# Gating a tile ahead of the next tile's taps, and splitting the attention weights early, in a hybrid attention and SSD layer

## The diff under test

Five edits. (1) `gate_first`: for tiles of blocks 1 to 3, ACT does `conv_tanh(n - 1)` ahead of `conv_in(n)` and DVE does `conv_gate(n - 1)` ahead of `conv_taps(n)`. (2) In `own_steps` of DVE the take of t = 4 stands ahead of `g_matrix`. (3) The 18 weights of k, v, q and gate (`PRE`) are split during blocks 1 and 2, one every second tile: SP loads the raw weight four tiles ahead, ACT and POOL split it (`pre_high`, `pre_low`) in two slots of their own, SP stores both parts to `w_parts`; the attention stage loads them already split. (4) In `rope_in` the `next_split` goes behind the two activations. (5) `rotate_low(1)` goes ahead of the four additions into kz.

```diff
+def gate_first(n):
+    return TILES[n][1] >= 1
...
+PRE = [("k",), ("v",)] + [(kind, kv, j) for kv in range(KV) for kind in ("q", "gate") for j in range(4)]
+PRE_AT = {18 + 2 * i: i for i in range(len(PRE))}
+PRE_SLOTS = 2
...
 def ready_split(l):
     key = LOADS[l]
-    return key[0] == "x" and key[1] > 0 and key[2:] in KEPT
+    return key in PRE or key[0] == "x" and key[1] > 0 and key[2:] in KEPT
...
+        pre_raw = place("pre_raw", [P, PRE_SLOTS, KT * P], at=o_a + 16 * K)
+        pre_lo = place("pre_lo", [P, PRE_SLOTS, KT * P], F32R, at=o_a + 16 * K)
+        pre_hi = place("pre_hi", [P, PRE_SLOTS, KT * P], F32R)
...
+            def pre_load(i):
+                s = i % PRE_SLOTS
+                if i >= PRE_SLOTS:
+                    sp.wait_ge(*pre_stored[s].at(2 * (i // PRE_SLOTS)))
+                sp.dma_start(pre_raw[:, s, :], w_tiles[WTILE[PRE[i]]]).then_inc(*pre_landed[s].done())
+
+            def pre_store(i):
+                s = i % PRE_SLOTS
+                sp.wait_ge(*prelo_ready.at(i + 1))
+                for part, of in enumerate((pre_hi, pre_lo)):
+                    sp.dma_start(w_parts[len(KEPT) + i, part], of[:, s, :].bitcast(F32)).then_inc(*pre_stored[s].done())
...
+                if key[0] == "x":
+                    if TILE[key] - 4 in PRE_AT:
+                        pre_load(PRE_AT[TILE[key] - 4])
+                    if TILE[key] - 7 in PRE_AT:
+                        pre_store(PRE_AT[TILE[key] - 7])
...
+            def pre_high(i):
+                s = i % PRE_SLOTS
+                act.wait_ge(*pre_landed[s].at(i // PRE_SLOTS + 1))
+                act.activation(pre_hi[:, s, :], pre_raw[:, s, :], ACT.Copy).then_inc(*prehi_ready.done())
...
+                    former = n and not (b == LAST and g and t == 0)
+                    if former and gate_first(n):
+                        conv_tanh(TILES[n - 1])
                     conv_in(key)
-                    if n and not (b == LAST and g and t == 0):
+                    if former and not gate_first(n):
                         conv_tanh(TILES[n - 1])
                     next_split(key)
+                    if n - 1 in PRE_AT:
+                        pre_high(PRE_AT[n - 1])
...
                 conv_gate(tiles[3])
+                take(tiles[2])
                 g_matrix(s)
-                take(tiles[2])
                 take(tiles[3])
...
-                    if n == 1:
-                        conv_gate(TILES[0])
+                    former = n and not (b == LAST and g and t == 0)
+                    if former and (n == 1 or gate_first(n)):
+                        conv_gate(TILES[n - 1])
                     if b and t == 0:
                         edges(b, g)
                     conv_taps(key)
-                    if n > 1 and not (b == LAST and g and t == 0):
+                    if former and not (n == 1 or gate_first(n)):
                         conv_gate(TILES[n - 1])
...
+            def pre_low(i):
+                s = i % PRE_SLOTS
+                pool.wait_ge(*prehi_ready.at(i + 1))
+                pool.tensor_tensor(pre_lo[:, s, :], pre_raw[:, s, :], pre_hi[:, s, :].bitcast(F32), ALU.subtract
+                                   ).then_inc(*prelo_ready.done())
...
                     next_split(key)
+                    if TILE[key] - 1 in PRE_AT:
+                        pre_low(PRE_AT[TILE[key] - 1])
```

More of the change, by code:

```diff
@@ L156, with kept @@
 KEPT = {key[2:]: n for n, key in enumerate(k for k in LOADS if k[0] == "x" and k[1] == 0)}
+PRE = [("k",), ("v",)] + [(kind, kv, j) for kv in range(KV) for kind in ("q", "gate") for j in range(4)]
+PRE_AT = {18 + 2 * i: i for i in range(len(PRE))}
+PRE_SLOTS = 2
 def ready_split(l):
     key = LOADS[l]
-    return key[0] == "x" and key[1] > 0 and key[2:] in KEPT
+    return key in PRE or key[0] == "x" and key[1] > 0 and key[2:] in KEPT
+def kept(l):
+    return len(KEPT) + PRE.index(LOADS[l]) if LOADS[l] in PRE else KEPT[LOADS[l][2:]]
 SPLITS = [l for l in range(NL) if not ready_split(l)]
@@ L345, in program @@
         cs_dram = nc.dram_tensor("cs_dram", [NH, OWN], F32, kind="Internal").ap()
-        w_parts = nc.dram_tensor("w_parts", [len(KEPT), 2, P, KT * P], F32, kind="Internal").ap()
+        w_parts = nc.dram_tensor("w_parts", [len(KEPT) + len(PRE), 2, P, KT * P], F32, kind="Internal").ap()
         def par(name, n=None, m=None):
@@ L405, in program @@
         w_landed = [Signal(f"w_landed{n}", 16) for n in range(SLOTS)]
+        prehi_ready, prelo_ready = Signal("prehi_ready"), Signal("prelo_ready")
+        pre_landed = [Signal(f"pre_landed{n}", 16) for n in range(PRE_SLOTS)]
+        pre_stored = [Signal(f"pre_stored{n}", 16) for n in range(PRE_SLOTS)]
         w_stored = [Signal(f"w_stored{n}", 16) for n in range(SLOTS)]
@@ L492, in load @@
                 if ready_split(l):
-                    first = LOAD[("x", 0) + LOADS[l][2:]]
-                    sp.wait_ge(*w_stored[first % SLOTS].at(stores_of_slot(first)))
+                    if LOADS[l] in PRE:
+                        i = PRE.index(LOADS[l])
+                        sp.wait_ge(*pre_stored[i % PRE_SLOTS].at(2 * (i // PRE_SLOTS) + 2))
+                    else:
+                        first = LOAD[("x", 0) + LOADS[l][2:]]
+                        sp.wait_ge(*w_stored[first % SLOTS].at(stores_of_slot(first)))
                     for part, to in enumerate((w_hi, w_lo)):
-                        sp.dma_start(to[:, l % SLOTS, :].bitcast(F32), w_parts[KEPT[LOADS[l][2:]], part]
+                        sp.dma_start(to[:, l % SLOTS, :].bitcast(F32), w_parts[kept(l), part]
                                      ).then_inc(*w_landed[l % SLOTS].done())
@@ L1033, in finish_hi @@
                     act.wait_ge(*unit_filled.at(UNIT[("br", g - 1, KT - 1)] + 1))
+                else:
+                    for s in range(PRE_SLOTS):
+                        act.wait_ge(*pre_stored[s].at(len(PRE)))
                 for t in range(4):
@@ L1143, in rope_in @@
                 bank = filled(key)[:, cols]
-                next_split(key)
                 act.wait_ge(*ra_ready.at(r - 1))
@@ L1150, in rope_in @@
                 act.activation(rf_hi[:, cols], rf[:, r % 2, cols], ACT.Copy).then_inc(*rfhi_ready.done())
+                next_split(key)
             act.wait_ge(*g_ready.at(OT * GROUPS))
@@ L1675, in _ @@
             rotate_b(0)
+            rotate_low(1)
             for kv in range(KV):
@@ L1681, in _ @@
             ins.then_inc(*rot_ready.done())
-            rotate_low(1)
             dve.wait_ge(*vz_ready.at(2))
```

## What the kernel has to compute

```python
h = standardize(x) * (1.0 + scale[:, None, :]) + shift[:, None, :]
q, k, v, g_attn, z, xbc, dt_raw, g_merge = split_columns(h @ w_in, IN_WIDTHS)
# branch A: partial rotary on q, k; sliding-window attention with sinks; times silu(g_attn)
y_attn = sliding_window_sink_attention(q, k, v, sinks) * jax.nn.silu(g_attn)
# branch B: xbc = silu(causal depthwise conv, 4 taps); chunked scan; times silu(z); grouped RMS norm
y_ssd = mamba2_ssd_branch(z, xbc, dt_raw, conv_w, conv_b, dt_bias, a_log, d_skip, norm_w)
g_a, g_s = jnp.split(jax.nn.sigmoid(g_merge + b_merge), N_BRANCHES, axis=-1)
out = (g_a * (y_attn @ w_br_attn) + g_s * (y_ssd @ w_br_ssd)) @ w_out
return standardize(ALPHA * x + gate[:, None, :] * out) * ln_g + ln_b
```

## Baseline

| | us |
|---|---|
| median of 3 runs | 974.09 |
| lowest, highest | 971.44, 989.55 |
| the profiled execution: its time | 970.84 |
| its span on the slowest core (core 0) | 969.0 |
| spans of the eight cores | 961.9 to 969.0 |

### Its profile

The page is one execution under the profiler, slowest core; times in us unless marked ns, Lnnn a source line. Parts: engine busy times, 40 slices in busy tenths (PEclk is TensorE's granted clock), DMA queues, the critical chain, the costliest instruction groups (busy, mean ns, idle before and its releaser), DMA issues.

```text
span 969.0 us, 13282 instructions; the slowest of 8 cores (961.9 to 969.0 us)
## 1 busy us (share of the span) xinstructions
PE 887.5 (92%) x4888; PEld 747.6 (77%) x4888; DVE 608.2 (63%) x1164; ACT 387.5 (40%) x711; POOL 374.3 (39%) x211
## 2 busy tenths in 40 slices
PE   0378999999999999999999997998898899999995
PEld 0357787777787787787788895796787689998995
DVE  5867875576765676666577525565566565646744
ACT  2446744441332332333334433323314336655551
POOL 2644865400012100021003842441451478676772
PEclk9999999999999999999999999899899899999998
DMA  8799865795543674453445572463463235444461
GB/s 277 240 312 337 258 215 184 212 302 176 174 139 117 185 240 147 137 171 101 145 155 158 167 236 92 135 207 94 129 217 110 90 125 183 151 150 156 127 215 47
DMA packets 53008, 169.87 MB, mean 175 GB/s; under 512 B 5040, under 2 KB 14544, under 8 KB 51408
## 3 DMA queue, kind: packets, MB, share of 16 engines
q1 hardware_dynamic: 44576, 164.80, 53.9%
q10 hardware_dynamic: 8368, 4.23, 1.9%
HBM read 146.96 MB, written 22.05 MB: 174 GB/s over the span
## 4 chain that ended last, share of the span: by engine, by line
PE 79%; DVE 8%; POOL 4%; DMA 4%; issue 2%; ACT 2%; SPq 1%; DVEq 0%; ACTq 0%; POOLq 0%
PE ubank L589 20%; PE ubank L591 20%; PE ubank L590 20%; PE bank_o L658 5%; PE bank_x L644 3%; DMA w_raw<-w_tiles 3%; POOL w_lo L1849 3%; PE ubank L688 2%; PE ubank L690 2%; PE ubank L689 2%; DVE conv L1416 1%; DVE th L1288 1%; PE bank_y L559 1%; PE bank_y L756 1%; DMA xn<-x 1%
## 5 line engine op out<-in xcount | busy, mean ns | idle before, releaser
L589 PE MATMUL ubank<-h_hi,w_hi 128*128 128x512 f32 (+3 forms) x944 | 353.3, 374 | 20.3 <-DVE conv L1451 19.2
L1849 POOL TENSOR_TENSOR w_lo<-w_raw,w_hi 128x1024 fp32r<-128x1024 f32 x106 | 253.3, 2399 | 286.2 <-ACT w_hi L915 286.1
L591 PE MATMUL ubank<-h_hi,w_lo 128*128 128x512 f32 (+3 forms) x944 | 341.7, 362 | 0.0
L590 PE MATMUL ubank<-h_lo,w_hi 128*128 128x512 f32 (+3 forms) x944 | 341.5, 362 | 0.0
L589 PEld LDWEIGHTS ubank<-h_hi,w_hi 128*128 128x128 f32 x944 | 182.0, 193 | 49.3 <-DVE conv L1451 20.6
L590 PEld LDWEIGHTS ubank<-h_lo,w_hi 128*128 128x128 f32 x944 | 182.4, 193 | 27.0 <-issue 2.6
L591 PEld LDWEIGHTS ubank<-h_hi,w_lo 128*128 128x128 f32 x944 | 181.7, 193 | 27.4
L1416 DVE SCALAR_TENSOR_TENSOR conv<-ubank,prm,conv 128x509 f32<-128x509 f32 (+2 forms) x192 | 143.8, 749 | 37.0 <-ACT hist L1062 30.7
L1057 ACT ACTIVATE conv<-ubank,prm 128x512 f32<-128x512 f32 x64 | 49.8, 777 | 286.4 <-PE ubank L591 286.4
L915 ACT ACTIVATE w_hi<-w_raw 128x1024 fp32r<-128x1024 f32 x106 | 110.9, 1054 | 32.5 <-PE ubank L591 21.4
L1858 POOL TENSOR_TENSOR h_lo<-hf,h_hi 128x512 fp32r<-128x512 f32 x28 | 37.8, 1349 | 178.5 <-DVE h_hi L1271 178.5
(11 more groups left out here) (237 smaller groups left out, 1303.3 us busy)
## 6 DMA issues: line engine op xcount, KB each, us to landing
w_raw<-w_tiles SPq DMA_DIRECT2D x106, 512.0 KB, 3.7
w_hi<-w_parts SPq DMA_DIRECT2D x60, 512.0 KB, 4.7
w_lo<-w_parts SPq DMA_DIRECT2D x60, 512.0 KB, 5.7
ada_w<-w_ada SPq DMA_DIRECT2D x12, 1024.0 KB, 17.4
w_parts<-w_hi SPq DMA_DIRECT2D x20, 512.0 KB, 3.8
w_parts<-w_lo SPq DMA_DIRECT2D x20, 512.0 KB, 5.5
xn<-x SPq DMA_DIRECT2D x4, 2048.0 KB, 16.5
csb<-cs_dram ACTq DMA_DIRECT2D x8, 512.0 KB, 6.1
```

The costliest lines, as they stand in the source:

```text
L589: pe.matmul(out_ap, a_hi, m_hi, start=first, stop=False)
L590: pe.matmul(out_ap, a_hi, m_lo, start=False, stop=False)
L591: return pe.matmul(out_ap, a_lo, m_hi, start=False, stop=last)
L1849: pool.tensor_tensor(w_lo[:, l % SLOTS, 0:n], w_raw[:, l % SLOTS, 0:n], w_hi[:, l % SLOTS, 0:n].bitcast(F32), ALU.subtract).then_inc(*lo_r ...
```

## Expected

TensorE was taken as the bound, through its waits and slow clock. On core 7, slowest, 964.6 - 16.2 (gate waits) - 8.5 (clock) - 2.3 (attention stage) = 937.6, plus 1.8 = 939.4; forecast 941 us, range 932 to 955.

## Timing with the edit

New time over old: 0.9699, so faster.

| | before | after |
|---|---|---|
| median of 4 runs each, us | 972.77 | 942.24 |
| range of the runs after, us | | 940.29 to 947.3 |
| ratio after / before | | 0.9699, 95% interval 0.9645 to 0.9754 |
| span of the profiled execution, slowest core | 969.0 (core 0) | 945.5 (core 4) |

The account below looks back on a forecast made before the run.

Parts of the forecast that it names:

- The bound and the stalls: Block 3, groups 1 to 3: TensorE bounds; six waits on conv_gate, 19.2 us, shrink to three of about 1.0 us.
- 19.2 - 3 x 1.0 = 16.2: Block 3: us gained on the gate's waits, first stall of each group gone, about 1.0 us left of each second.
- The clock: Block 3's three stretches: the low clock goes with the waits, returning 15.4 us on core 0, 8.5 on core 7.
- Rival (b): Block 3: stalls shrink but what is left still drops the clock, +7.7 us on core 0, time 947; chance 0.09.
- Rival (a): Block 3: each group's second stall stays as long, +7 us, and half the clock's 15.4 stays, time 953; chance 0.10.
- Edit 3a: Blocks 1 and 2: added weight splits and traffic cost 0, DMA share 0.86, up to 43 us of DVE time hidden.
- Rival (d): Blocks 1 and 2: POOL's splits block DVE and the delay reaches TensorE, 90 us, time 1031; chance 0.04.
- Edit 3b: Attention stage: without 18 splits the rf_lo and ptb_lo waits go, gain 2.3 us, bounds 0 and 4; heavier loads hidden.
- The total: Whole kernel: core 0 at 935.1 us, core 7 slowest at 937.6, median forecast 941.

Follow-up runs that it names:

- gate_only: Kernel before with only the tanh and gate of a tile put ahead of the next tile's activation and taps, blocks 1 to 3: 941.07 us, ratio 0.9692.
- stall2b: Changed kernel with two chained idle memsets on DVE ahead of the gate of t = 3, block 3, groups 1 to 3: 959.13 us, ratio 0.9863.
- late_split: Changed kernel with the tanh ahead of the weight split on ACT in the attention stage's gate units: 937.61 us, ratio 0.9659.
- ln_late: Changed kernel with the layer norm's gain and bias transfers issued later, with a load of branch 3: 940.32 us, ratio 0.9678.
- dif_ln_mix: Changed kernel with differences behind the gate of t = 3, last-branch split behind mix_hi, and layer norm's gain and bias loaded later: 936.11 us, ratio 0.9637.
- no_split: Changed kernel without the early splitting of k, v, q and gate weights in blocks 1 and 2: 942.35 us, ratio 0.9708.
- split_only: Kernel before with only the k, v, q and gate weights split early, in blocks 1 and 2: 970.14 us, ratio 1.0.
- stall1: Changed kernel with one idle memset of 1.1 us on DVE ahead of the gate of t = 3, block 3, groups 1 to 3: 947.39 us, ratio 0.9747.

## Review

### Why the prediction was right or wrong

**The bound and the stalls.** Right. Edit 1 alone has the gain (gate_only), the first stall of each group went whole, and the gate of t = 3 started at 596.97 where the working said 597.0. The size of what is left was off: 0.5 us each and not 1.0, because TensorE, done with its tile at 596.6, still has four transposes of 0.60 us before it needs the bank. The term "19.2 - 3 x 1.0 = 16.2" measured 17.7.

**The clock.** "The whole 15.4 us comes back": the clock is full in block 3 on all eight cores, as said. The price was too high by 1.4 us on core 0, since "(1 - clock) x length" counts low clock that fell into the waits, and the waits were in the sum already. The row behind it, a clock of 1.00 behind a wait of 1.5 us, was nearer to the edge than the text said: at 1.8 us 3 of 24 dropped the clock, at 3.4 us 22 of 24. Rival (b) is out for stalls of 0.5 us; at 1.8 us it would already have held in part. Rival (a), a second stall as long as before, would have cost about what stall2b did: it came to 959, where the rival said 953.

**Edit 3a.** Close in its share, DMA 0.85 on core 0 against 0.86 worked out, and right in its cover on seven cores, where TensorE works 284.99 of 285 or more. On core 1 the cover failed once, for 1.5 us. The prediction had looked at what stands behind `pre_high` on ACT and found `h_full`; but with edit 1 the next tile's tanh stands there too. Its raw weight was late, up to 5.6 us on core 0 and 7.2 on core 1, and the tanh and DVE's gate behind it with it. Rival (d), POOL's lock on DVE, is seen and mostly hidden. DVE's lines in blocks 1 and 2 on core 0 (count; busy us, mean ns; idle before), before and after:

```profile
L1271 DVE CAST h_hi<-hf 128x512 fp32r<-128x512 f32 x16 | 6.7, 419 | 0.3
L1260 DVE TENSOR_SCALAR xn<-xn,mv,rstd 128x1024 f32<-128x1024 f32 x8 | 6.1, 809 | 0.0
```

```profile
L1318 DVE TENSOR_SCALAR xn<-xn,mv,rstd 128x1024 f32<-128x1024 f32 x8 | 11.6, 1485 | 0.0
L1329 DVE CAST h_hi<-hf 128x512 fp32r<-128x512 f32 x16 | 10.4, 650 | 2.6 <-ACT hf L983 2.5
```

The x scaling and the cast are stretched, by 5.5 + 3.7 = 9.2 us of the at most 43, the taps and the gates (682 ns) are not, and DVE had 90 us to spare. It is edit 3 that does it: with edit 1 alone, in gate_only, they take 806 and 419 ns. A small edge operation is caught as well; on core 1, beside a split of POOL, one took 1.18 us instead of 0.16, 12 us before the wait of 1.5 us. The rule of the Trainium skill (SBUF — State Buffer, Who interferes with whom) agrees with these lines: the scaling and the cast are of the kinds that take the shared port pair, the taps and gates read PSUM and one SBUF tile. In the attention stage the same rule is seen from the other side: with no split of POOL beside them, four ys_lo of core 4 take 1.43 us where the earlier trace rows has 5.48 (1.65 was worked out).

```profile
850.97 1.43 DVE L1783 TENSOR_TENSOR ys_lo<-agate,ys_hi 128x256 fp32r<-128x256 f32 x4
```

**Edit 3b is the step that failed.** "Gain 2.3 us" and "Hidden; four units of lead are 11 us". The gain was 0.5 us in the mean and -1.4 on core 4. The short ys_lo and the end of the rf_lo wait came as told, but ptb_lo's wait stayed at 1.1 us or more, and pbuf's joined it on six cores. The lead was counted for the consumer of the weight, TensorE, which indeed never waited for a transfer. But a raw weight has another reader before that: its split, which stands three units ahead on ACT with a tanh behind it, so the lead was about one unit. And the queue was costed without the layer norm's 1 MB in its midst. late_split (2.2 us shorter, pbuf gone, late weights still there) and ln_late (3.1 us shorter) each show one half. The mean stretch of 120.0 in dif_ln_mix, 3.7 us under the 123.7 of before, is what edit 3b was good for once nothing was late: inside the bounds of 0 and 4, above the 2.3 taken.

**Edits 2, 4 and 5** were costed at 0. With raw weights they cost 1.9 us of the stretch (no_split). With split ones the stretch is 122.0 us without them (split_only) and 123.2 with them, both with late weights, and the cores of each are spread over some 3.3 us; that points the same way, but no run shows it by itself.

**The total** came within 1.2 us partly as misses cancelled. On core 0 (935.5 against 935.1) the gates gave 1.5 us more and the clock 1.4 less, and the attention stage 1.6 less, of which 0.9 came back as its wait on mix_lo went. Core 7 came to 940.3 against 937.6, as its block 1 began 3.5 us later than in the trace of before, a spread that the sum took from one execution. And the slowest core of this execution was core 4, with a wait of 3.1 us on mix_lo and a clock drop that the sum had nowhere. The margin from a span to the median was partly luck too: the 3.3 us came from a median of three with the 989.55 us run in it.

### What to carry to other kernels

A wait that recurs is worth more than its length if the clock falls with it: shorten it below what the clock bears (here pauses of 1.6 us dropped it in 0 of 24 cases) before chasing shorter ones, price only the low clock that lies outside the wait, and move the gate or copy that frees a bank ahead of everything on its engine that nobody awaits. When transfers are made heavier, count the lead not for the last consumer but for the first instruction that waits for one on an in-order engine, and ask what is queued behind it; put such prefetch work behind the work of the present unit, and keep side transfers out of the run. The same pattern, ACT waiting for a raw weight with a tanh behind it, showed in three places of this kernel: block 0, blocks 1 and 2, and the attention stage.

### What the runs showed of the hardware that I had not expected

- The clock's answer to a pause of TensorE is graded, and not the same for equal pauses: 0 of 24 at 0.5 us, 0 of 24 at 1.6 us, 3 of 24 at 1.8 us, 18 of 24 at 2.8 us, 22 of 24 at 3.4 us and 24 of 24 at 3.6 us. On one core of stall1 two of three equal stalls dropped it, and on six cores none. The 1.2 GHz level lasted 3.4 or 6.8 us in these places, and in the longer pauses it set in up to 1.4 us before TensorE went on.
- In the changed kernel the cores moved 261 to 265 GB/s each for 285 us at a DMA share of 0.82 to 0.89, all eight at once, and TensorE waited on one of them alone, for 1.5 us. The 306 GB/s at a share of 1, from the earlier trace rows, held on core 0 (263 / 0.85 = 309); on the others the same quotient is 298 to 323.
- A DMA shortfall need not show as a wait on DMA where the bound is: TensorE's lines name pbuf and mix_lo, both of DVE, and only ACT's line names the transfer.
